# Expert rows gathered for each token by indirect DMA, in place of two dense products over all experts

**Profile.** One profiled execution on the slowest core, in us unless ns is written; L12 is line 12 of the kernel. 1 busy time (PEld: TensorE's weight loads), 2 busy tenths in 40 slices (PEclk: granted clock), 3 DMA queues, 4 the chain that ended last, 5 costly groups with the idle time before them and its releaser, 6 DMA issues.

```text
span 2530.3 us, 38021 instructions
## 1 busy us (share of the span) xinstructions
PE 2443.8 (97%) x13493; PEld 2069.5 (82%) x13493; DVE 1632.4 (65%) x2743; ACT 905.3 (36%) x1472; POOL 455.0 (18%) x455
## 2 busy tenths in 40 slices
PE   7999989999999999999999999999999999999998
PEld 5997868887797888888788888888788888888886
DVE  5535553434443288889699999995276666666664
ACT  4253334445333122222344444443232232233322
POOL 0000000000000000000477777774010001111000
PEclk9999997779999999999999999999999999999999
DMA  4212210001332133333244444446476666666661
GB/s 135 92 48 87 78 36 27 19 9 64 112 119 67 67 125 122 125 121 124 100 167 166 166 166 162 162 163 219 153 233 193 191 197 199 197 189 187 191 193 50
DMA packets 203938, 330.26 MB, mean 131 GB/s; under 512 B 12117, under 2 KB 133026, under 8 KB 201794
## 3 DMA queue, kind: packets, MB, share of 16 engines
q1 hardware_dynamic: 180354, 219.27, 27.6%
q0 software_dynamic: 23488, 109.72, 12.1%
HBM read 255.55 MB, written 73.40 MB: 130 GB/s over the span
## 4 chain that ended last, share of the span: by engine, by line
PE 92%; DVE 3%; ACT 2%; issue 1%; DMA 1%; SPq 0%; POOL 0%; ACTq 0%; DVEq 0%
PE ps L404 76%; PE ps L1633 4%; PE ps L1595 4%; PE ps L760 2%; PE ps L776 1%; PE ps L667 1%; DMA hid<-act_dram 1%; PE ps L1421 1%; PE ps L359 1%; PE ps L739 1%; ACT PT L985 0%; PE ps L681 0%; DVE wL L389 0%; ACT Pr L976 0%; PE ps L664 0%
## 5 line engine op out<-in xcount | busy, mean ns | idle before, releaser
L1584 POOL TENSOR_TENSOR oneI<-oneE,rest 128x512 bf16<-128x512 bf16 x256 | 356.0, 1409 | 661.6 <-DVE oneE L1573 661.5
L404 PE MATMUL ps<-actH,UTh 128*128 128x512 f32 x1024 | 412.1, 402 | 5.9 <-DVE UTl L1663 5.9
L404 PE MATMUL ps<-actH,UTl 128*128 128x512 f32 x1024 | 401.6, 392 | 0.0
L404 PE MATMUL ps<-actL,UTh 128*128 128x512 f32 x1024 | 399.8, 390 | 0.0
L404 PE MATMUL ps<-Vh,Wh 128*128 128x512 f32 x1024 | 398.5, 389 | 0.7 <-ACT ga L1656 0.7
L404 PE MATMUL ps<-Vl,Wh 128*128 128x512 f32 x1024 | 398.3, 389 | 0.0
L404 PE MATMUL ps<-Vh,Wl 128*128 128x512 f32 x1024 | 398.3, 389 | 0.0
L1656 ACT ACTIVATE ga<-ps 128x512 f32<-128x512 f32 x128 | 76.4, 597 | 546.1 <-PE ps L404 546.1
L1724 DVE TENSOR_TENSOR Vl<-Vraw,Vh 128x1024 fp32r<-128x1024 f32 x128 | 156.1, 1220 | 150.5 <-ACT Vh L1710 150.4
L1663 DVE TENSOR_TENSOR UTl<-ps,UTh 128x512 fp32r<-128x512 f32 x256 | 164.5, 685 | 115.5 <-ACT UTh L1649 109.5
L404 PEld LDWEIGHTS ps<-actH,UTh 128*128 128x128 f32 x1024 | 193.2, 189 | 42.7 <-DVE UTl L1663 6.8
(11 more groups left out here) (324 smaller groups left out, 4029.8 us busy)
## 6 DMA issues: line engine op xcount, KB each, us to landing
Uraw<-in_peer_u SPq DMA_DIRECT2D x128, 512.0 KB, 3.7
Vraw<-in_peer_v POOLq DMA_DIRECT2D x128, 512.0 KB, 4.2
act_dram<-ga SPq DMA_DIRECT2D x128, 256.0 KB, 2.1
G_dram<-Gst POOLq DMA_DIRECT2D x16, 2048.0 KB, 6.8
Gt<-G_dram SPq DMA_DIRECT2D x32, 1024.0 KB, 8.3
hid<-act_dram SPq DMA_DIRECT2D x128, 256.0 KB, 3.2
wraw<-in_w_in SPq DMA_DIRECT2D x12, 1024.0 KB, 5.0
wraw<-in_w_in SPq DMA_DIRECT2D x16, 512.0 KB, 3.6
```

What stands on the lines that cost most here:

```text
L404: ins = e.matmul(out_ap, a, b, start=first_mm and i == 0, stop=last_mm and i == n - 1)
L1584: ins = e.tensor_tensor(oneI[:, q % 2, k], oneE[:, q % 2], rest[:, bass.ds(n * 4, 4)].unsqueeze(2).broadcast_to([P, 4, P]), ALU.mult)
```

**Old kernel.**

| what | before |
|---|---|
| time, median of 3 runs (lowest to highest) | 2504.45 us (2504.21 to 2538.57) |
| span of the profiled execution | 2530.3 us |
| TensorE (PE) busy | 2443.8 us, 97% |
| VectorE (DVE) busy | 1632.4 us, 65% |
| ScalarE (ACT) busy | 905.3 us, 36% |
| GpSimd (POOL) busy | 455.0 us, 18% |
| DMA | 330.26 MB, mean 131 GB/s |

**Reference program.**

```python
# u: the normed tokens; 8 heads, 128 keys a half, top 16, 128*128 = 16384 experts
q = (ut @ w_q).reshape(TOK_BLOCK, PEER_HEADS, 2, KEY_HALF)
sc = jnp.einsum('thid,ind->thin', q, sub_keys)
v_top, i_top = lax.top_k(sc, PEER_TOPK)
cand = v_top[:, :, 0, :, None] + v_top[:, :, 1, None, :]
cand_idx = i_top[:, :, 0, :, None] * N_KEYS + i_top[:, :, 1, None, :]
...
best, pos = lax.top_k(cand, PEER_TOPK)
idx = jnp.take_along_axis(cand_idx, pos, axis=-1)
gate = jax.nn.softmax(best, axis=-1)
act = jax.nn.gelu(jnp.einsum('td,thkd->thk', ut, peer_u[idx]), approximate=False)
return jnp.einsum('thk,thkd->td', gate * act, peer_v[idx])
```

**Modification.** The dense passes, the one-hot matrices and both DRAM buffers of the expert part go. A token sits in one partition, and each of its 128 picks is a slot. For every slot of a tile of tokens GpSimd issues an indirect DMA that fetches 128 rows of the first table, one to each partition, by the expert numbers in `idx`; VectorE forms the 128 dots with `u2tok` in one instruction. ScalarE applies Gelu to groups of eight slots, VectorE multiplies in the gates, and ScalarE writes a diagonal matrix of the weights for each slot. A second indirect DMA, 16 slots behind, fetches the rows of the second table, and TensorE adds them up in PSUM by two plain float32 products with the diagonal matrix. The routing of the first tile of tokens runs ahead of the slots, that of the next tile is spread over the slots of the current one, and the last norm goes tile by tile. The streams are unrolled: 512 slots, 1024 gathers.

```diff
+    R2 = at("R2", 201.25, [P, 2, P_HEADS * TOPK])
+
+    NU_BUF, NV_BUF, N_DIAG, GRP, LEAD = 8, 8, 4, 8, 16
+    Ub = at("Ub", 28, [P, NU_BUF, D])
+    Vb = at("Vb", 60, [P, NV_BUF, D])
+    diag = at("diag", 92, [P, N_DIAG, P])
+    wffn = at("wffn", 164, [P, D])
+    wfin = at("wfin", 98, [P, D])
+    acts = at("acts", 102, [P, TT, P])
+    gelu = at("gelu", 104, [P, TT, P])
+    ost = at("ost", 172, [P, D])
+    gts = at("gts", 202.5, [P, 2, P])
+    idx = at("idx", 106, [P, TT, P], U32)
...
+            if c == NPQ + 4:
+                e.wait_ge(wn_in[0], 16)
+            if NPQ + 4 <= c < NPQ + 4 + TT:
+                t = c - NPQ - 4
+                e.tensor_tensor(u2tok[:, t, :], u2tok[:, t, :], wffn[:], ALU.mult).then_inc(u2_gain, 1)
             if c > NPQ:
...
+        e.scalar_tensor_tensor(out=idx[:, t, :], in0=R2[:, 0, :], scalar=float(P), in1=R2[:, 1, :],
+                               op0=ALU.mult, op1=ALU.add).then_inc(idx_ready, 1)
+        yield 0.3
...
+    def pool_experts(e):
+        e.wait_ge(gemm_done, 2 * NCH)
+        e.wait_ge(w_lo, NCH)
+
+        def gather(dst, table, n, got):
+            t, s = n // SLOTS, n % SLOTS
+            e.indirect_dma_start(dst, None, table, bass.IndirectOffsetOnAxis(ap=idx[:, t, s:s + 1], axis=0)
+                                 ).then_inc(got, 16)
+
+        for n in range(NSL + LEAD):
+            if n < NSL:
+                if n % SLOTS == 0:
+                    e.wait_ge(idx_ready, n // SLOTS + 1)
+                wait_if(e, dot_done, n - NU_BUF + 1)
+                gather(Ub[:, n % NU_BUF, :], peer_u, n, u_got[n % NU_BUF])
+            if n >= LEAD:
+                m = n - LEAD
+                wait_if(e, out_mm, m - NV_BUF + 1)
+                gather(Vb[:, m % NV_BUF, :], peer_v, m, v_got[m % NV_BUF])
+
+    def dve_dot(e, n):
+        t, s = n // SLOTS, n % SLOTS
+        ub = Ub[:, n % NU_BUF, :]
+        e.wait_ge(u_got[n % NU_BUF], 16 * (n // NU_BUF + 1))
+        e.tensor_tensor_reduce(ub, ub, u2tok[:, t, :], 1.0, 0.0, ALU.mult, ALU.add, acts[:, t, s:s + 1]
+                               ).then_inc(dot_done, 1)
+
+    def dve_weight(e, g):
+        t, cs = g // GPB, slice(g % GPB * GRP, (g % GPB + 1) * GRP)
+        e.wait_ge(gelu_done, g + 1)
+        e.tensor_tensor(gelu[:, t, cs], gelu[:, t, cs], gts[:, t % 2, cs], ALU.mult).then_inc(w_ready, 1)
+
+    def act_gelu(e, g):
+        t, cs = g // GPB, slice(g % GPB * GRP, (g % GPB + 1) * GRP)
+        e.wait_ge(dot_done, (g + 1) * GRP)
+        e.activation(gelu[:, t, cs], acts[:, t, cs], ACT.Gelu).then_inc(gelu_done, 1)
+
+    def act_diag(e, g):
+        e.wait_ge(w_ready, g + 1)
+        for n in range(g * GRP, (g + 1) * GRP):
+            t, s = n // SLOTS, n % SLOTS
+            wait_if(e, out_mm, n - N_DIAG + 1)
+            e.activation(diag[:, n % N_DIAG, :], ident[:], ACT.Copy, scale=gelu[:, t, s:s + 1]).then_inc(diag_done, 1)
+
+    def out_bank(t, hf):
+        return ps[:, 2 * (t % 2) + hf, :]
+
+    def pe_expert(e, n):
+        t, s = n // SLOTS, n % SLOTS
+        if s == 0:
+            wait_if(e, o_add, 2 * (t - 1))
...
+        e.wait_ge(v_got[n % NV_BUF], 16 * (n // NV_BUF + 1))
+        e.wait_ge(diag_done, n + 1)
...
-    def pe_hidden(e, E, x, turn=True):
-        e.wait_ge(t_lo, 2 * E + 2)
-        wait_if(e, h_gelu, E - 1)
-        product3(e, ps[:, x % 2, :], [(UTh[:, x % 2, k, :], UTl[:, x % 2, k, :], actH[:, k, :], actL[:, k, :])
-                                      for k in range(KD)]).then_inc(h_mm, 1)
...
+            ins = e.matmul(out_bank(t, hf), diag[:, n % N_DIAG, :], Vb[:, n % NV_BUF, hf * 512:(hf + 1) * 512],
+                           start=s == 0, stop=s == SLOTS - 1)
+        ins.then_inc(out_mm, 1)
...
-    def pe_second(e, E, g):
-
-        e.wait_ge(wt_lo, E + GRP)
-        e.wait_ge(vt_lo, E + GRP)
-        for b in range(2 * TT):
-            t, hf = b // 2, b % 2
-            wait_if(e, o_add, 2 * E + b - 7)
-            ts, cs = slice(t * P, (t + 1) * P), slice(hf * 512, (hf + 1) * 512)
-            product3(e, ps[:, b, :], [(Wh[g][:, k, ts], Wl[g][:, k, ts], Vh[g][:, k, cs], Vl[g][:, k, cs])
-                                      for k in range(GRP)]).then_inc(o_mm, 1)
...
+            for n in range(NSL):
+                pe_expert(e, n)
...
+            act_gates(e, 0)
+            for g in range(TT * GPB):
+                t, gg = g // GPB, g % GPB
+                act_gelu(e, g)
+                if g >= 1:
+                    act_diag(e, g - 1)
+                if gg == EXP_GROUP and t + 1 < TT:
+                    act_gates(e, t + 1)
+                if gg == OUT // GRP and t >= 1:
+                    act_norm(e, t - 1)
+            act_diag(e, TT * GPB - 1)
+            act_norm(e, TT - 1)
...
+            for _ in route(e, o, 0):
+                pass
+            dve_gates(e, o, 0)
+            e.wait_ge(wn_in[1], 16)
+            for n in range(NSL):
+                t, s = n // SLOTS, n % SLOTS
+                if s == 0 and t + 1 < TT:
+                    pieces, spent = route(e, o, t + 1), 0.0
+                dve_dot(e, n)
+                if s % GRP == GRP - 1 and n >= GRP:
...
+                        if spent > (s + 1) * 50.0 / ROUTED and s < ROUTED - 1:
                             break
...
+                if s == GATES and t + 1 < TT:
+                    dve_gates(e, o, t + 1)
+                if s == OUT - 1 and t >= 1:
+                    dve_add_output(e, t - 1)
+                if s == NORM + GRP and t >= 1:
+                    dve_norm(e, o, t - 1)
+            dve_weight(e, TT * GPB - 1)
+            dve_add_output(e, TT - 1)
+            dve_norm(e, o, TT - 1)
```

More of the change, by code:

```diff
@@ L188, in block_kernel @@
     u2tok = at("u2tok", 108, [P, TT, D])
-    rt = at("rt", 108, [P, 3, S])
     sc = at("sc", 124, [P, TT, 2 * P_HEADS, P])
@@ L549, in sp_front @@
             e.dma_start(raw(c).rearrange("p (k n) -> p k n", k=chunks[c][3]), chunks[c][2]).then_inc(w_inq[c % 2], 16)
+            if c == first["pq"] + 2:
+                e.wait_ge(gemm_done, 2 * first["pq"])
+                e.dma_start(wffn[:], norm_ffn_w.rearrange("(a n) -> a n", a=1).broadcast_to([P, D])).then_inc(wn_in[0], 16)
+        e.wait_ge(gemm_done, 2 * NCH)
+        e.dma_start(wfin[:], norm_final_w.rearrange("(a n) -> a n", a=1).broadcast_to([P, D])).then_inc(wn_in[1], 16)
     SMALL = 16 * 14
@@ L1362, in block_kernel @@
     u2_tok = sem("u2_tok")
+    u2_gain = sem("u2_gain")
     sk_in = sem("sk_in")
@@ L1369, in block_kernel @@
     g_exp = sem("g_exp")
[L1370 to L1395, removed]
+    idx_ready = sem("idx_ready")
+    wn_in = [sem(f"wn_in{s}") for s in range(2)]
+    u_got = [sem(f"u_got{s}") for s in range(NU_BUF)]
+    v_got = [sem(f"v_got{s}") for s in range(NV_BUF)]
+    dot_done = sem("dot_done")
+    gelu_done = sem("gelu_done")
+    w_ready = sem("w_ready")
+    diag_done = sem("diag_done")
+    out_mm = sem("out_mm")
     o_add = sem("o_add")
@@ L1402, in block_kernel @@
     NPQ = first["pq"]
-    E_TILES = peer_u.shape[0] // P
-    NITER = E_TILES // (2 * GRP)
-    QPB = TB // 4
+    SLOTS = P_HEADS * TOPK
+    NSL = TT * SLOTS
+    GPB = SLOTS // GRP
     def pe_routing(e):
@@ L1475, in dve_routing @@
         e.wait_ge(sc_out, 2 * P_HEADS)
+        e.wait_ge(u2_gain, TT)
     def route(e, o, t):
@@ L1507, in route @@
         H8 = P_HEADS
[L1508 to L1511, removed]
+        yield from top16(2 * H8, lambda s: sc[:, t, s, :], lambda s: cur[:, s, :],
+                         lambda s, k: topv[:, s, k:k + 8], lambda s, k: topi[:, s, k:k + 8], 0.36)
         o.did(e.tensor_copy(topf[:], topi[:]))
@@ L1544, in route @@
         o.then(e.reciprocal(gsum[:, 1], gsum[:, 0]))
[L1545 to L1555, removed]
@@ L1557, in act_route, with act_gates @@
-    def act_route(e, t):
+        o.then(e.tensor_tensor(gts[:, t % 2, :].rearrange("p (h r) -> p h r", h=P_HEADS), gate[:, 1],
+                               gsum[:, 1].unsqueeze(2).broadcast_to([P, P_HEADS, TOPK]), ALU.mult))
+    def act_gates(e, t):
         e.wait_ge(g_shift, t + 1)
         e.activation(gate[:, 1], gate[:, 0], ACT.Exp).then_inc(g_exp, 1)
[L1561 to L1564, removed]
@@ L1568, in dve_onehots @@
[L1568 to L1578, removed]
@@ L1580, in pool_onehots @@
[L1580 to L1620, removed]
@@ L1624, in in_slot @@
[L1624 to L1630, removed]
-        for hf in range(2):
-            for k in range(4):
-                ins = e.transpose(ps[:, 2 + 2 * (x % 2) + hf, k * P:(k + 1) * P],
-                                  Uraw[:, x, (4 * hf + k) * P:(4 * hf + k + 1) * P], ident[:])
-            ins.then_inc(t_mm, 1)
-    def pe_hidden(e, E, x, turn=True):
-        e.wait_ge(t_lo, 2 * E + 2)
-        wait_if(e, h_gelu, E - 1)
-        product3(e, ps[:, x % 2, :], [(UTh[:, x % 2, k, :], UTl[:, x % 2, k, :], actH[:, k, :], actL[:, k, :])
-                                      for k in range(KD)]).then_inc(h_mm, 1)
```

(225 more changed lines are left out.)

86 lines of the change are left out of this document (7 added, 79 removed).

**Effect.** The edit saved 8.0% of the run time.

The changed kernel takes 2313.96 us in the median of 3 runs (2306.65 to 2374.05), where the kernel before takes 2504.45 us (2504.21 to 2538.57): the ratio is 0.9198, with a 95% interval of 0.909 to 0.9306. (The 2374.05 us came from an execution at a lower clock and is left out of the ratio.) It is faster by some 190 us. I had forecast 2410 us, less than half of that gain.

A forecast was written before the change was run, and what follows sets the result against it. Data movement was to replace TensorE as the bound: 886 us in front, 55 us routing, about 1470 us gathers and some 20 us make 2431 us; less 26 us about 2405, rounded to 2410 us, range 2230 to 2800.

The forecast's parts named there:

- The frame: The unchanged work in front of the expert part: 886 us, with 26 us off because the earlier span lay above its median.
- The first routing: Routing of the first token block, which nothing hides after the change: at most 67 us, taken as 55 us.
- The transfers: Expert part: 1024 gathers, 537 MB at the software queue's 358 GB/s, need 1500 us, 1.46 us a gather.
- 20 us around them: Around the gathers: some 20 us for filling and the last norm.
- The 308 GB/s of one store: Rate of the 2048 KB stores in the kernel before, landed in 6.8 us with all latency in it.
- Issue: GpSimd issuing indirect gathers: two to three times a plain load's 528 ns, 1.1 to 1.6 us, 1100 to 1600 us in all.
- My strongest way to the other side: GpSimd spends 1.9 us a gather, 1950 us in all, kernel 2890 us; break-even 1.53 us; chance of slower overall 0.33.
- VectorE counted by its time alone: Expert part: 512 dots of 1.22 us take 625 us, plus four routings of about 55 us; below transfers and issue.
- The rest: Expert part: TensorE's 1024 plain products and ScalarE's 512 small diagonals stay below, and eight buffers each hide the latency.

**Why the prediction was wrong.**

The main cause of the outcome first. The dense expert part, 1645 us with TensorE busy nearly throughout, was replaced by 55 us of routing that nothing hides and 1399 us of gathers with the end: 191 us less in the two traces, 190 us less in the measured times. The gathers go at the pace at which GpSimd can issue them: 0.94 us of work and 0.30 us to the next, 1.24 us, times 1024, plus about 101 us, nearly all of it in 153 gathers that two-operand instructions of VectorE held up. With VectorE's dot replaced by a plain sum of the rows (one operand read, no product written back) the gathers went from 1377 us to 1302 us, first to last; with half the bytes and the dot they did not get shorter but took 1533 us, and with half the bytes and the sum 1301 us.

- **The frame held.** I took 886 us of unchanged work in front, less 26 us by which the profiled execution of before lay above its median. In the trace after, the front took 858 us, 27 us less than in the trace before, with the granted clock at 0.90 in place of 0.76 between 400 and 600 us. So the 26 us were rightly taken off, though nothing in the forecast said where they lay.
- **The first routing held.** I took 55 us, at most 67 us; the trace shows 55 us.
- **The transfers: the step that failed.** I divided the bytes of the software queue by the time that its packets took, got 358 GB/s, which is 1.46 us for 512 KB and 1500 us in all, and took it for the rate that sets the pace. The sum then had 1470 us, 30 us less than that, for which I gave no reason, and 20 us around them. They took 1399 us, 91 us less, and that is the whole miss of the 2410 us forecast, 96 us, but for the rounding. With the 1500 us that the rate gives, the forecast would have lain 30 us further off. The same transfers run at 420 GB/s: with plain loads in place of the gathers the same bytes took 1.263 us each. The rate read from one queue of the kernel before was thus not what the engines can do; why its packets took longer there stays open. The 308 GB/s of one store, with its latency, was no ceiling either.
- **Issue: size in the range, partly by luck, and ranked too low.** I had an indirect issue at two to three times the plain 0.53 us, 1.1 to 1.6 us, and kept it below the transfers. It is 0.94 us, less than twice, and only the 0.30 us to the next one, for which I had no term, bring it to 1.24 us. Undisturbed it is level with the 1.25 us that the transfers need; what makes it bind is that issues are held up, to 1.346 us on average. My strongest way to the other side, 1.9 us a gather, did not happen on average, but single gathers took up to 2.38 us.
- **VectorE counted by its time alone.** I found that its dots (626 us measured, 625 us forecast) stay below the gathers, and left it at that. Its 803 us of work in the part bound nothing by their sum, but by when they fell they cost the gathers some 96 of the 101 us.
- **The rest stayed below, as I said without a number.** TensorE's expert products took 1016.5 us and ScalarE's diagonals 190.5 us, and the eight buffers sufficed: GpSimd's idle times beyond the 0.30 us add up to 7 us.

The Trainium skill ("SBUF — State Buffer", section "SBUF: two separate sides") says that VectorE and GpSimd share a pair of ports that the one which starts first holds for its whole instruction, and that VectorE with two SBUF inputs conflicts only with a GpSimd operation that reads SBUF. The runs agree where VectorE starts first: 154 of 164 gathers that started inside such an instruction ended 0.81 us after it, none of about 290 was lengthened beside a one-operand sum, and none of 99 plain loads beside two-operand instructions. Where GpSimd starts first they don't show a hold: 470 dots of the changed kernel started while a gather was at work, and they lasted 1.225 us on average and at most 1.25 us. The port itself no trace shows, and that it is the reading of the row numbers from SBUF that makes the gather sensitive is an inference.

What stays open: in the changed kernel dots held 136 gathers for 78 us, and two-operand passes of the routing and the norm 17 for 17 us. With the later tiles' routing taken out the dots alone held 35, for 23 us; so some 55 us come from dots that the routing shifts, and how it shifts them was only read from the timelines. The plain sum drops the second operand and the write of the product together, and no run parts the two for a large pass. And no run had both limits away, so a pace below 1.24 us was not seen.

**What to carry to other kernels.**

Price a stream of gathers by two floors, issue per gather and bytes over the rate that a bare stream of plain loads reaches, and take the larger; here they were 1.24 and 1.25 us, so either alone would have done. Then look at what the other engines do at the moment of each issue: here an instruction of VectorE with two operands in SBUF held up the indirect DMAs that started inside it, so the order and the phase of the two mattered more than VectorE's total. And before a speed-up by fewer bytes, see whether the earlier landing moves the consumer onto the next issue.

**What the runs showed of the hardware that was not expected.**

Halving the bytes of every gather made the gathers 156 us slower (1533.0 against 1376.7 us from first to last; the rest of the 185 us between the two kernels' times lies in front of them): the rows landed after 3.6 us in place of 6.3 us, the dots came to lie across the next issues, and with a one-operand sum in the dot's place all of it was gone. The hold is clean: the gather ends 0.81 us after VectorE's instruction ends, and a gather that starts first is not lengthened. Gathers of scattered rows of 4 KB reached 418 to 420 GB/s, the rate of plain loads of consecutive rows.
